# Gate and up groups with three pairs of k-blocks by seven products instead of two, in a new order of jobs

### What is the reference?

```python
def _swiglu(x, w_gate, w_up, w_down):
    return (jax.nn.silu(x @ w_gate) * (x @ w_up)) @ w_down

x = x + 0.5 * _swiglu(_rmsnorm(x, ffn1_norm[l]), ffn1_w_gate[l], ffn1_w_up[l], ffn1_w_down[l])
# mixer: u = rmsnorm(x) @ w_in, two kinds of attention, x = x + (...) @ w_out
x = x + 0.5 * _swiglu(_rmsnorm(x, ffn2_norm[l]), ffn2_w_gate[l], ffn2_w_up[l], ffn2_w_down[l])
x = _rmsnorm(x, final_norm[l])
```

### What was edited?

Each of the 20 groups now has three pairs, the k-blocks 12 and 13, 14 and 15, and 10 and 11. A "mixed" job holds k-blocks 8 and 9 of both gate and up. A group is eleven jobs: plain, plain, blocks (first pair), mixed, blocks (second), blocks (third), plain, sums (first), sums (second), sums (third), plain. For the first pair the double addition of sum_blocks is replaced by a transfer that GpSimd issues: it reads two up blocks from HBM again and adds them onto two blocks in the raw slot; VectorE keeps the two single additions. The other two pairs get all their additions on VectorE, and the adds of the first and second pair stand in step 3, those of the third in step 6. The additions of the gate results move to steps 7 and 9, the silu to step 10, and the low part of the moved hidden block (moved_low) from step 8 to step 3. The raw slots change places from group to group. The third pair's x sums take the place of part of the attention tiles and are built beside those of the other two, and the preparation of the attention moves to a later phase. The loops over groups are unrolled. The diff below is cut to the group.

```diff
-SEVEN_PAIRS = (12, 14)
-SEVEN_JOBS = (("plain", 0), ("plain", 1), ("blocks", 2), ("blocks", 3), ("plain", 4), ("sums", 2), ("sums", 3),
-              ("plain", 5), ("plain", 6), ("plain", 7), ("plain", 8), ("plain", 9))
-SEVEN_FREED_BY = (-4, -3, -2, -1, 0, 1, 5, 6)
+GROUP_PAIRS = (12, 14, 10)
+GROUP_JOBS = (("plain", 0), ("plain", 1), ("blocks", 2), ("mixed", 3), ("blocks", 4), ("blocks", 5), ("plain", 6), ("sums", 2),
+              ("sums", 4), ("sums", 5), ("plain", 7), ("plain", 8), ("plain", 9))
+GROUP_PAIR_OF = {2: 0, 4: 1, 5: 2}
+GROUP_PLACE = (0, 1, 2, 3, 0, 1, 3, 3)
+GROUP_FREED_BY = (-4, -3, -2, -1, 0, 1, 3, 6)
+GROUP_NEXT_PLACES = (2, 0, 1, 3)
+SUMMED_BY_TRANSFERS = (0,)
+GROUP_SUMS_AT = tuple((3, 5, 6)[m] if m in SUMMED_BY_TRANSFERS else (1, 3, 6)[m] for m in range(3))
...
+        def raw_at(ph, i, raw):
+            if in_group(ph):
+                at = ph["places"][i][GROUP_PLACE[raw]] if raw < 8 else ph["places"][i + 1][raw - 8]
+            else:
+                at = ph["places"][0][raw % 4]
+            return w_raw[:, at, :]
...
                 def seven_chunks(i):
                     for j in range(8):
...
+                        after_wide = j == 0 and i == 0 and ph["after"]["kind"] == "seven_wide"
+                        sp.wait_ge(lo_made, lo_value(seven_base(ph, i) + (-6 if after_wide else GROUP_FREED_BY[j])))
+                        dst = raw_at(ph, i, j).rearrange("p (k n) -> p k n", n=2 * STRIP)
+                        kind, _ = next(e for e in GROUP_JOBS if e[1] == j)
                         if kind == "plain":
+                            sp.dma_start(dst, source(i, {0: 0, 1: 1, 6: 4, 7: 5}[j])).then_inc(landed[j % 4], 16)
                         else:
+                            k = 8 if kind == "mixed" else GROUP_PAIRS[GROUP_PAIR_OF[j]]
+                            first_landed = mixed_landed if kind == "mixed" else blocks_landed[GROUP_PAIR_OF[j]]
+                            sp.dma_start(dst[:, 0:2, :], source(i, k // 4)[:, k % 4:k % 4 + 2, :]).then_inc(first_landed, 16)
+                            sp.dma_start(dst[:, 2:4, :], source(i, 4 + k // 4)[:, k % 4:k % 4 + 2, :]).then_inc(landed[j % 4], 16)
...
+            def add_blocks(ph, i):
+                source = weights_of(ph)
+                for raw, m in GROUP_PAIR_OF.items():
+                    if m not in SUMMED_BY_TRANSFERS:
+                        continue
+                    k = GROUP_PAIRS[m]
+                    blocks = raw_at(ph, i, raw).rearrange("p (q n) -> p q n", n=2 * STRIP)
+                    pool.wait_ge(lo_made, lo_value(seven_base(ph, i) + GROUP_JOBS.index(("blocks", raw))))
+                    nc.gpsimd.dma_start(blocks[:, 0:4:2, :], source(i, 4 + k // 4)[:, k % 4:k % 4 + 2, :],
+                                        accum_op=ALU.add).then_inc(block_sums[m], 16)
...
                 def silu():
-                    act.wait_ge(seven_step, seven_steps(ph, i) + 5)
+                    act.wait_ge(seven_step, seven_steps(ph, i) + 4)
                     for t in range(2):
                         ins = nc.scalar.activation(silu_out[:, t, :], silu_out[:, t, :], ACT.Silu, scale=rstd_tok[:, t:t + 1])
                     ins.then_inc(silu_done, 1)
-                for n in range(10):
-                    seven_high(ph, i, n + 2, ph["next_kn"] if at_end and n >= 8 else ph["kn"], silu if n == 7 else None)
-                    if n == 3:
+                for n in range(11):
+                    seven_high(ph, i, n + 2, ph["next_kn"] if at_end and n >= 9 else ph["kn"], silu if n == 10 else None)
+                    if n == 5:
                         act.wait_ge(psum_freed, freed_value(s - 1))
-                        nc.scalar.activation(silu_out[:, 0, :], psum[:, 4, :], ACT.Copy).then_inc(first_product, 1)
-                    if n == 7 and not (isinstance(i, int) and i == 0):
+                        nc.scalar.activation(silu_out[:, 1, :], psum[:, 4, :], ACT.Copy).then_inc(first_product, 1)
+                    if n == 3 and i:
                         moved_high(ph["moved"] + i, i - 1)
...
             def sum_blocks(ph, i, m):
-                b = w_raw[:, 2 + m, :].rearrange("p (q n) -> p q n", n=2 * STRIP)
+                raw = next(r for r, pair in (GROUP_PAIR_OF if in_group(ph) else WIDE_PAIR_OF).items() if pair == m)
+                b = raw_at(ph, i, raw).rearrange("p (q n) -> p q n", n=2 * STRIP)
                 done = weight_sums_value(ph, i, m)
-                dve.wait_ge(lo_made, lo_value(seven_base(ph, i) + 2 + m))
-                nc.vector.tensor_tensor(b[:, 0:4:2, :], b[:, 0:4:3, :], b[:, 2:3, :].broadcast_to([P, 2, 2 * STRIP]), ALU.add).then_inc(weight_sums, 1)
+                if by_transfer(ph, m):
+                    dve.wait_ge(block_sums[m], 16 * (group_count(ph, i) + 1))
+                else:
+                    dve.wait_ge(lo_made, lo_value(seven_base(ph, i) + jobs_of(ph).index(("blocks", raw))))
+                    nc.vector.tensor_tensor(b[:, 0:4:2, :], b[:, 0:4:3, :], b[:, 2:3, :].broadcast_to([P, 2, 2 * STRIP]), ALU.add).then_inc(weight_sums, 1)
+                    done += 1
+                    dve.wait_ge(weight_sums, done)
+                nc.vector.tensor_tensor(b[:, 3, :], b[:, 0, :], b[:, 3, :], ALU.add).then_inc(weight_sums, 1)
                 dve.wait_ge(weight_sums, done + 1)
-                nc.vector.tensor_tensor(b[:, 3, :], b[:, 0, :], b[:, 3, :], ALU.add).then_inc(weight_sums, 1)
-                dve.wait_ge(weight_sums, done + 2)
                 nc.vector.tensor_tensor(b[:, 1, :], b[:, 3, :], b[:, 1, :], ALU.add).then_inc(weight_sums, 1)
+            def first_gate(ph, i):
+                dve.wait_ge(chunk_used, used_value(seven_base(ph, i) + 5))
+                dve.wait_ge(first_product, seven_count(ph, i) + 1)
+                nc.vector.tensor_tensor(silu_out[:, 0, :], psum[:, 0, :], silu_out[:, 1, :], ALU.add).then_inc(seven_step, 1)
             def seven_gates(ph, i):
                 done = seven_steps(ph, i)
-                dve.wait_ge(chunk_used, used_value(seven_base(ph, i) + 6))
-                dve.wait_ge(first_product, seven_count(ph, i) + 1)
-                first = silu_out[:, 0, :]
-                nc.vector.tensor_tensor(seven_up[:, 0, :], psum[:, 6, :], first, ALU.add).then_inc(seven_step, 1)
-                nc.vector.tensor_tensor(first, psum[:, 0, :], first, ALU.add).then_inc(seven_step, 1)
-                dve.wait_ge(seven_step, done + 1)
+                dve.wait_ge(chunk_used, used_value(seven_base(ph, i) + 9))
+                nc.vector.tensor_tensor(seven_up[:, 0, :], psum[:, 6, :], silu_out[:, 1, :], ALU.add).then_inc(seven_step, 1)
+                dve.wait_ge(seven_step, done + 2)
                 nc.vector.tensor_tensor(seven_up[:, 1, :], psum[:, 7, :], seven_up[:, 0, :], ALU.add).then_inc(seven_step, 1)
                 dve.wait_ge(seven_step, done + 3)
+                nc.vector.tensor_tensor(silu_out[:, 1, :], psum[:, 1, :], seven_up[:, 1, :], ALU.add).then_inc(seven_step, 1)
                 nc.vector.tensor_tensor(seven_up[:, 0, :], psum[:, 5, :], seven_up[:, 0, :], ALU.subtract).then_inc(seven_step, 1)
-                nc.vector.tensor_tensor(silu_out[:, 1, :], psum[:, 1, :], seven_up[:, 1, :], ALU.add).then_inc(seven_step, 1)
                 nc.vector.tensor_tensor(seven_up[:, 1, :], psum[:, 5, :], seven_up[:, 1, :], ALU.subtract).then_inc(seven_step, 1)
...
-                for n in range(10):
-                    if n == 9:
+                for n in range(11):
+                    if n == 10:
                         seven_ups(ph, i)
                         if at_end and ph["all_moved"] and ph["h_build"] is None:
                             seven_hidden(ph, i)
                             turn_blocks(s)
-                    seven_low(ph, i, n + 2, ph["next_kn"] if at_end and n >= 8 else ph["kn"])
-                    if n in (0, 2):
-                        sum_blocks(ph, i, n // 2)
-                    if n == 6:
+                    seven_low(ph, i, n + 2, ph["next_kn"] if at_end and n >= 9 else ph["kn"])
+                    for m in range(3):
+                        if n == GROUP_SUMS_AT[m]:
+                            sum_blocks(ph, i, m)
+                    if n == 7:
+                        first_gate(ph, i)
+                    if n == 9:
                         seven_gates(ph, i)
-                    if n == 8 and not at_first:
+                    if n == 3 and not at_first:
                         moved_low(i - 1, g - 1)
...
+            def mixed_chunk(c):
+                w = w_split[:, split_at(c), :, :].rearrange("p l (k n) -> p l k n", n=2 * STRIP)
+                for h, bank in enumerate((0, 2)):
+                    pe.wait_ge(lo_made, lo_value(c) - 1 + h)
+                    for k in range(2):
+                        x = x_split[:, 4, k, :, :]
+                        for a, b in ((0, 0), (0, 1), (1, 0)):
+                            for t in range(2):
```

(82 more changed lines are left out.)

236 lines of the change are left out of this document (132 added, 104 removed).

### Where does the old version spend its time?

One profiled execution on the slowest core, in us unless ns is written; L12 is line 12 of the kernel. 1 busy time (PEld: TensorE's weight loads), 2 busy tenths in 40 slices (PEclk: granted clock), 3 DMA queues, 4 the chain that ended last, 5 costly groups with the idle time before them and its releaser, 6 DMA issues.

```text
span 1812.1 us, 22169 instructions
## 1 busy us (share of the span) xinstructions
PE 1800.3 (99%) x8296; PEld 1500.2 (83%) x8296; DVE 1412.1 (78%) x1665; ACT 962.1 (53%) x1190; POOL 21.5 (1%) x19
## 2 busy tenths in 40 slices
PE   9999999999999999999999999999999999999998
PEld 7888888888888888888888888888888888888887
DVE  7889898889898868666666566889887887678865
ACT  7555445555455546555656445555445555345554
POOL 0000000000000000100000000000000000000000
PEclk9999999999999999999999999999999999999999
DMA  9565655555666657655464466665655557566653
GB/s 334 202 220 201 212 194 192 201 199 199 213 213 225 223 171 245 196 175 169 155 193 162 160 224 223 203 219 197 216 191 193 202 197 258 190 205 224 218 173 114
DMA packets 234115, 367.01 MB, mean 203 GB/s; under 512 B 16560, under 2 KB 95152, under 8 KB 234032
## 3 DMA queue, kind: packets, MB, share of 16 engines
q1 hardware_dynamic: 233120, 364.44, 59.2%
q10 hardware_dynamic: 912, 1.48, 0.2%
HBM read 346.85 MB, written 2.10 MB: 193 GB/s over the span
## 4 chain that ended last, share of the span: by engine, by line
PE 99%; DVE 0%; DMA 0%; issue 0%; ACT 0%; POOL 0%; DVEq 0%; SPq 0%
PE psum L1927 72%; PE psum L1968 14%; PE psum L1840 7%; PE psum L1845 3%; PE psum L1949 1%; PE psum L2117 0%; PE psum L2128 0%; PE psum L2163 0%; PE psum L2143 0%; DVE x_res L1789 0%; DMA w_raw<-in_ffn_gate 0%; PE psum L1807 0%; PE psum L1805 0%; PE psum L1806 0%; PE psum L1899 0%; PE psum L2176 0%
## 5 line engine op out<-in xcount | busy, mean ns | idle before, releaser
L1927 PE MATMUL psum<-w_split,x_split 128*128 128x512 f32 x3792 | 872.9, 390 | 0.0
L1927 PEld LDWEIGHTS psum<-w_split,x_split 128*128 128x128 f32 x3792 | 710.4, 188 | 149.0 <-DVE w_split L1252 1.4
L755 ACT ACTIVATE w_split<-w_raw 128x1024 fp32r<-128x1024 f32 (+1 forms) x520 | 518.6, 1013 | 457.7 <-PE psum L1927 326.7
L1252 DVE TENSOR_TENSOR w_split<-w_raw,w_split 128x1024 fp32r<-128x1024 f32 (+1 forms) x520 | 586.4, 1163 | 95.4 <-ACT w_split L755 89.9
L1927 PE MATMUL psum<-w_split,h_planes 128*128 128x512 f32 x1920 | 439.1, 390 | 0.0
L1927 PEld LDWEIGHTS psum<-w_split,h_planes 128*128 128x128 f32 x1920 | 360.0, 188 | 75.4 <-DVE w_split L1252 1.3
L1102 DVE TENSOR_TENSOR w_split<-w_raw,w_split 128x1024 fp32r<-128x1024 f32 (+1 forms) x244 | 284.0, 1190 | 94.2 <-ACT w_split L645 92.4
L645 ACT ACTIVATE w_split<-w_raw 128x1024 fp32r<-128x1024 f32 (+1 forms) x244 | 247.1, 1032 | 207.2 <-PE psum L1927 158.6
L1968 PE MATMUL psum<-w_split,pair_sums 128*128 128x512 f32 x624 | 162.7, 390 | 0.0
L1968 PEld LDWEIGHTS psum<-w_split,pair_sums 128*128 128x128 f32 x624 | 117.2, 188 | 24.2
L1968 PE MATMUL psum<-w_split,x_split 128*128 128x512 f32 x360 | 94.8, 390 | 0.0
(11 more groups left out here) (240 smaller groups left out, 1046.9 us busy)
## 6 DMA issues: line engine op xcount, KB each, us to landing
w_raw<-in_ffn_up SPq DMA_DIRECT2D x67, 1024.0 KB, 5.4
w_raw<-in_ffn_gate SPq DMA_DIRECT2D x66, 1024.0 KB, 7.9
w_raw<-in_ffn_down SPq DMA_DIRECT2D x64, 1024.0 KB, 5.7
w_raw<-in_w_in SPq DMA_DIRECT2D x48, 512.0 KB, 4.8
w_raw<-in_w_in SPq DMA_DIRECT2D x24, 1024.0 KB, 5.2
w_raw<-in_ffn_gate SPq DMA_DIRECT2D x42, 512.0 KB, 5.5
w_raw<-in_ffn_up SPq DMA_DIRECT2D x40, 512.0 KB, 5.8
w_raw<-in_w_out SPq DMA_DIRECT2D x16, 1024.0 KB, 5.1
```

The source lines that it names most:

```text
L755: nc.scalar.activation(w_split[:, n % 2, 0, part[0]:part[1]], w_raw[:, slot, part[0]:part[1]], ACT.Copy).then_inc(hi_made, 1)
L1252: nc.vector.tensor_tensor(w_split[:, n % 2, 1, part], w_raw[:, slot, part], w_split[:, n % 2, 0, part].bitcast(F32), ALU.subtract).then_in ...
L1927: ins = mm(psum[:, bank + t, :], x[:, a, t * P:(t + 1) * P], w[:, b, k, :], start=kk == from_ and (a, b) == (0, 0) and t in begins, stop=k ...
```

### How long did it take before?

| | |
|---|---|
| median of three runs | 1813.33 us (1812.99 to 1813.91) |
| profiled execution | 1813.86 us, its span 1812.1 us |
| TensorE matmul busy | 1800.3 us, 99% of the span |
| VectorE busy | 1412.1 us, 78% |
| ScalarE busy | 962.1 us, 53% |
| GpSimd busy | 21.5 us, 1% |
| HBM read | 346.85 MB, 193 GB/s over the span |
| granted TensorE clock, mean | 0.998 of full |

### What did the forecast say?

TensorE was taken to bound the time, with VectorE having a few microseconds left per group. 1813 - 13.5 (matmuls saved) + 155 (waits) + 8 (x sums) = 1962 us, 8 times in 10 within 1895 to 2020 us.

### What happened to the run time?

Run time went up by 10.2%.

The kernel with the change takes 1998.39 us (1997.22 to 2000.34), 1.102 times the 1813.3 us of the kernel before (95% interval 1.100 to 1.104): 185 us more.

A forecast was written before the change was run, and what follows sets the result against it.

The forecast's parts named there:

- the saved matmuls: In each of 20 groups, two k-blocks take 21 matmuls instead of 24; at 0.225 us each this saves 13.5 us.
- before job 6: VectorE reaches job 6's split about 8 us after job 3, TensorE has 4.1 us of work: wait about 3.9 us per group.
- before job 9: In step 6 the third pair's adds hold up the high part of job 9: about 2.2 us of wait.
- job 10: The third pair's adds in step 6 also hold up job 10, by some 0.4 us.
- the silu: At a group's end the gate adds follow job 11's split, so the silu ends about 1.6 us after job 10.
- what was added for groups that build sums: Some more wait where x sums are built, entered in the sum as 8 us.
- the adding transfer landed late: Held open without a size: if the adding transfer lands late, each group loses more.

### Why was the prediction right, and where it was off?

**The direction and the cause were right.** The prediction said that the saved matmuls (60 of 0.225 us, 13.5 us) would be swamped by waits of TensorE for weights that VectorE splits too late, because the adds stand ahead of the split of job 6 while TensorE has only two short jobs left to do. (Jobs and steps of a group are counted from 0: job 6 is the plain job behind the two blocks jobs, job 9 the sums job of the third pair.) The changed kernel took 1998 us against 1813 us, 185 us more, with TensorE waiting 129 us: 66 us before job 6, 44 us nearly all before job 9, 19 us for the silu. That this is a matter of place and not of the amount of VectorE's work was shown twice. With the third pair's adds moved from step 6 to step 5, the same work, the kernel took 1938 us and the wait before job 9 fell from 44 to 4 us. With the adding transfer undone, so that VectorE made all the first pair's adds itself, in step 1 instead of step 3, VectorE had 20 us more work in all and the kernel took 1943 us.

**The main cause in numbers.** Of the 185 us, the waits are +129 us and the saved matmuls -13.6 us. About 47 us are TensorE at half clock behind such waits: it was busy for 101.4 us while the granted clock stood at half, and a matmul starts every 0.427 us there and every 0.227 us at full clock. It struck job 6 in 16 groups, job 9 in ten and job 0 in two, by some 1.6 us each and more in two of them. Some 22 us are left. Most of that is the restart behind a wait, which the row of a wait does not count: at the full clock the next twelve matmuls start 0.30 us later than the wait and their usual spacing account for (median of 32 waits), and 0.30 us for 60 waits is an estimate of 18 us.

**The single waits** were sized well before job 6 (forecast 3.9, measured 3.53 us) and before job 9 (2.2 and 1.91 us) and too high for job 10 (0.4 us, but it never waited) and the silu (1.6 us, on average 1.0). With what was added for groups that build sums the waits were put at 163 us and came to 129 us: this term was 34 us too large.

**The step that failed: the clock was left out.** The prediction priced every matmul at full speed. In the group read closely the granted clock stood at half, 1.2 GHz, from 1.3 us after TensorE had taken up work again behind a wait of 3.53 us until 4.7 us after, and 28 such stretches cost about 47 us in all. With matmuls of zeros put into the waits, 420 of them in all, the mean clock was 0.993 in place of 0.971 and the kernel took 1967 us, 31 us less. The Trainium skill, in "TensorE: Matmul & The Clock Gate", part 1 on the HAM clock gate, says that the array's clock is gated between 1.2 and 2.4 GHz by how busy it has been; the two levels in this trace agree. The two misses, waits too large by 34 us and clock and restarts missing by about 69 us, partly cancel, which is luck, and left the forecast of 1962 us 36 us low, inside its range of 1895 to 2020 us. The clock also doubles what a mended wait gives back: with the second pair's adds moved from step 3 to step 4 the kernel took 1940 us, 58 us less, of which 28 us are waits and about 27 us clock.

**A second cause of the wait before job 6 was not seen.** The forecast gave that whole wait to VectorE. In fact the load of job 6's weights landed late as well: its slot was free at 354.5 us, but SyncE was issuing 16 small transfers for 11.3 us and came to the load at 358.3 us, so that ScalarE could start at 363.8 us, after TensorE had run dry. With the second pair's adds moved to step 4, behind that split, 2 us of wait stayed in most groups, and in the group read it ended with the load. With the load issued first as well, the waits before job 6 vanished, but the kernel still took 1925 us: the moved hidden part, which had to go elsewhere, lengthened the wait before job 9 to 3.06 us, and put later still it lengthened the wait for the silu (1923 us). So what is moved into a full step shows up at the next wait. A step that is not full takes it for nothing: at the end of step 5 of the changed kernel VectorE had nothing to do for 2.25 us in the group read, and the third pair's adds put there lengthened no other kind of wait in total. That move and the others together were not run, so how much of the 185 us could be got back is open.

**The transfer was not late.** The prediction held open that each group would lose more if the adding transfer landed late. It landed in a median of 6.1 us after its issue, and in one group read closely VectorE took its result 11.9 us after the issue. Neither VectorE's instructions (1218 ns with it and without it) nor the weight loads (5.3 us) were slower beside it. It saved VectorE 1.2 us a group, but the two single adds behind it made the crowded step 3 1.4 us longer; with all three adds in step 1, behind a plain and a mixed job, the wait before job 6 fell from 3.53 to 2.20 us.

### What carries over to other kernels?

Before TensorE work is cut, lay the helper engines' queues beside TensorE's jobs one by one: an add is free behind a long job and costs its full time, and the clock's besides, ahead of the split that a short job is waiting for. Ask the same of every queue that feeds the job, the one that issues transfers too, since the second-latest input takes over as soon as the latest is mended. Do not hand to a transfer the work that already lies in slack if its result must be taken where the engine is full.

### What did the hardware show that was not expected?

- The clock falls mostly after the work resumes, not in the wait. In the group read it was full from 367.2 to about 368.4 us and half to about 371.9 us, behind a wait that ended at 367.2 us; of the 28 stretches at half clock in the changed kernel, 25 began 0.1 to 1.6 us after the matmuls had resumed and three 0.2 to 1.3 us before. So the price is read in the job behind the wait.
- The length of a wait did not decide alone. The clock fell behind 15 of 16 waits of 3.53 us and behind none of three of 2.39 us, but with the third pair's adds moved to step 5 it fell behind one of three of 2.40 us. In the kernel with the second pair's adds in step 4, the load of job 6 issued first and the moved parts in step 8, no wait before job 6 was left, most waits were 2 us and less, and the mean clock was still 0.980: nine of its 19 stretches at half clock followed a wait of 1.9 to 2.0 us. The Trainium skill, in "TensorE: Matmul & The Clock Gate" under the second HAM failure mode, describes for another kernel a clock that swings between its two levels when TensorE is idle for short times between groups of matmuls; this run agrees.
- Sixteen transfers of 32 KB kept SyncE's queue for 11.3 us, 0.7 us each, where one weight load of 512 KB was issued in 0.37 us. The load behind them was issued 3.8 us after its slot had come free.
- Adding 512 KB from HBM onto a raw slot took 6.1 us from issue to landing, and 1.2 us of GpSimd.
